# The high halves of the attention outputs: the same cast on another engine, at another place in the order

## What was changed

The cast that makes `h_hi` of a group moves from VectorE's `outputs` to ScalarE, as an activation Copy. There it stands in step s after `exps` of group s and ahead of `probs_out` of group s-1, and waits for the values of group s-2. VectorE's subtraction, which makes `h_lo`, keeps its place and waits for ScalarE's cast. The loop of ScalarE is one step longer. The addresses move to a helper, `output_tile`.

```diff
             def attention():
-                for s in range(n_groups + 1):
+                for s in range(n_groups + 2):
                     if s < n_groups:
                         exps(2 * s)
                         exps(2 * s + 1)
...
-                    if s:
+                    if s >= 2:
+                        act.wait_ge(av_done, s - 1)
+                        to, src = output_tile(s - 2)
+                        act.activation(h_hi[:, to[0], to[1]], src, ACT.Copy).then_inc(o_rounded, 1)
+                    if 0 <= s - 1 < n_groups:
                         probs_out(2 * s - 2)
                         probs_out(2 * s - 1)
...
             def outputs(g):
-                dve.wait_ge(av_done, g + 1)
...
-                dve.tensor_copy(h_hi[:, to[0], to[1]], src).then_inc(o_rounded, 1)
+                to, src = output_tile(g)
                 dve.wait_ge(o_rounded, g + 1)
                 dve.tensor_tensor(h_lo[:, to[0], to[1]], src, h_hi[:, to[0], to[1]].bitcast(F32), ALU.subtract)\
                     .then_inc(o_ready, 1)
```

More of the change, by code:

```diff
@@ L423, in value_rows, with output_tile @@
             return (v_tok, cache_v[0:TS, 4, :]) if mixer == "A" else (v_tok_b, v_new_b[0:TS, :])
+        def output_tile(g):
+            mixer, i, h = items[2 * g]
+            k0, src = 4 * (mixer == "B"), psum[:, 6 + g % 2, 0:P]
+            if i == "s":
+                return (slice(k0, k0 + 4), slice(TP, T)), src.rearrange("p (k t) -> p k t", k=4)
+            return (k0 + h // 2, slice(i * P, (i + 1) * P)), src
         def keys_of(i):
@@ L1921, in outputs @@
             def outputs(g):
-                mixer, i, h = items[2 * g]
-                k0 = 4 * (mixer == "B")
-                dve.wait_ge(av_done, g + 1)
[L1926 to L1929, removed]
-                dve.tensor_copy(h_hi[:, to[0], to[1]], src).then_inc(o_rounded, 1)
+                to, src = output_tile(g)
                 dve.wait_ge(o_rounded, g + 1)
```

## What the kernel has to compute

```python
def dsa_block(k, v, ki, rel_table, top_k, q_pos, q, qi, wi):      # group A
    ...
    logits = jnp.where((top_score > -jnp.inf)[:, :, None, :], logits, -jnp.inf)
    p = jax.nn.softmax(logits, axis=-1).astype(v.dtype)
    return jnp.einsum('bqhk,bqkhd->bqhd', p, v_sel)

def fox_block(k, v, f_k, q_pos, q, f_q):                          # group B
    ...
    p = jax.nn.softmax(logits, axis=-1).astype(v.dtype)
    return jnp.einsum('bhqs,bshd->bqhd', p, v)

def mixer_ab(h, w, past):
    ...
    o = jnp.concatenate([o_a.reshape(B, T, D_A), o_b.reshape(B, T, D_B)], axis=-1)
    y = o @ w['ab_w_out']
```

## Where the time went without the edit

| | before |
|---|---|
| median of 3 runs, us | 3540.44 (3539.93 to 3541.22) |
| profiled execution: its own time, us | 3542.26 |
| profiled execution: span, us | 3540.5 |
| mean granted TensorE clock over the span | 0.974 |
| busy over the span: TensorE, VectorE, ScalarE, GpSimd | 95%, 41%, 29%, 34% |
| busy from 962 to 1000 us (38 us): TensorE, VectorE, ScalarE, GpSimd, us | 31.79, 31.12, 20.80, 21.04 |
| granted clock from 890 to 920, 920 to 962, 962 to 1000 us | 0.81, 0.80, 0.95 |

### Its profile

The page is one execution under the profiler, slowest core; times in us unless marked ns, Lnnn a source line. Parts: engine busy times, 40 slices in busy tenths (PEclk is TensorE's granted clock), DMA queues, the critical chain, the costliest instruction groups (busy, mean ns, idle before and its releaser), DMA issues. The chain is left out here.

```text
span 3540.5 us, 62056 instructions
## 1 busy us (share of the span) xinstructions
PE 3347.6 (95%) x25728; PEld 3217.2 (91%) x25728; DVE 1463.2 (41%) x2491; ACT 1031.7 (29%) x1565; POOL 1189.1 (34%) x570
## 2 busy tenths in 40 slices
PE   6999999899898999999999999999888989999997
PEld 5999999789488999999899999888888878999997
DVE  6533535475745342433412122357466453111113
ACT  4222212532544122123322222344322143122122
POOL 2433444223532334333243343323300023343332
PEclk9999999999899999999999999999899999999998
DMA  6443444254113343443233333222300012222222
GB/s 225 143 161 123 168 136 132 65 129 134 49 44 123 120 145 119 128 137 100 82 97 107 97 99 113 74 66 76 77 1 1 1 60 66 90 87 85 89 84 71
DMA packets 114278, 345.51 MB, mean 98 GB/s; under 512 B 22881, under 2 KB 26465, under 8 KB 113881
## 3 DMA queue, kind: packets, MB, share of 16 engines
q1 hardware_dynamic: 71776, 257.20, 23.5%
q10 hardware_dynamic: 42362, 86.33, 7.7%
HBM read 334.70 MB, written 8.79 MB: 97 GB/s over the span
## 5 line engine op out<-in xcount | busy, mean ns | idle before, releaser
L556 POOL TENSOR_TENSOR w_lo<-raw,w_hi 128x1024 fp32r<-128x1024 f32 x456 | 1102.2, 2417 | 2220.0 <-ACT w_hi L1154 2220.0
L649 PE MATMUL psum<-h_hi,w_hi 128*128 128x272 f32 x5120 | 1488.3, 291 | 6.3 <-ACT spare L1524 4.3
L649 PE MATMUL psum<-h_hi,w_lo 128*128 128x272 f32 x5120 | 1484.0, 290 | 0.0
L649 PE MATMUL psum<-h_lo,w_hi 128*128 128x272 f32 x5120 | 1476.4, 288 | 0.0
L649 PEld LDWEIGHTS psum<-h_hi,w_hi 128*128 128x128 f32 x5120 | 966.1, 189 | 15.8 <-issue 15.6
L649 PEld LDWEIGHTS psum<-h_lo,w_hi 128*128 128x128 f32 x5120 | 967.7, 189 | 0.2 <-issue 0.2
L649 PEld LDWEIGHTS psum<-h_hi,w_lo 128*128 128x128 f32 x5120 | 965.5, 189 | 0.0
L1154 ACT ACTIVATE w_hi<-raw 128x1024 fp32r<-128x1024 f32 x464 | 490.3, 1057 | 847.9 <-DMA raw<-in_w_stream 838.6
L649 PE MATMUL psum<-hid_hi,w_hi 128*128 128x272 f32 x2048 | 593.4, 290 | 0.0
L649 PE MATMUL psum<-hid_hi,w_lo 128*128 128x272 f32 x2048 | 592.7, 289 | 0.0
L649 PE MATMUL psum<-hid_lo,w_hi 128*128 128x272 f32 x2048 | 589.6, 288 | 0.0
(11 more groups left out here) (278 smaller groups left out, 2715.6 us busy)
## 6 DMA issues: line engine op xcount, KB each, us to landing
raw<-in_w_stream SPq DMA_DIRECT2D x464, 512.0 KB, 3.6
arena<-in_ada_wt ACTq DMA_DIRECT2D x128, 512.0 KB, 3.6
arena<-in_ada_wt SPq DMA_DIRECT2D x10, 512.0 KB, 14.1
spare<-in_ada_nat SPq DMA_DIRECT2D x8, 384.0 KB, 13.5
x<-in_x_t SPq DMA_DIRECT2D x1, 2176.0 KB, 13.6
out_y_t<-x SPq DMA_DIRECT2D x1, 2176.0 KB, 7.0
arena<-rel_spread ACTq DMA_DIRECT2D x4, 512.0 KB, 9.0
arena<-fox_rows ACTq DMA_DIRECT2D x2, 1024.0 KB, 5.8
```

The lines of the kernel that those rows point to most:

```text
L556: pool.tensor_tensor(w_lo[:, s], raw[:, s], w_hi[:, s].bitcast(F32), ALU.subtract).then_inc(w_split, 1)
L649: mm = pe.matmul(psum[:, 2 * u + b, 0:HT], a[:, slot, w], m[:, k, t], start=(k == 0 and i == 0), stop=(k == KD - 1 and i == 2))
```

## Expected

It took VectorE to set the attention's pace. Short steps 6.5 us and long steps 14.4 us made 21 us; about 1 us added and some 3 us absorbed left about 19.5 us, giving 3560 us, range 3551 to 3569.

## Measured

New time over old: 1.0054, so slower.

The kernel after takes 3559.31 us (median of 4 runs, 3557.18 to 3569.54) where the kernel before takes 3540.83 us (4 runs, 3539.93 to 3542.16): a ratio of 1.0054, with a 95% interval of 1.0042 to 1.0066. It is slower by 18.5 us.

A forecast was written before the change was run, and what follows sets the result against it.

The forecast's parts named there:

- VectorE sets the pace in the attention: Attention with 512 keys: a group takes 3.49 us, with no idle time of VectorE between first row maxima.
- the shift: VectorE's subtraction waits for ScalarE's cast and begins later: 0.86 us with 512 keys, 0.54 us with 128.
- a step with short tiles: Attention: about 12 of the 34 groups' steps, each costing 0.54 us, 6.5 us in all.
- long ones: Attention: 18 of the 34 groups' steps, each costing about 0.8 us, 14.4 us in all.
- some 3 us of older waits: Attention: VectorE's waits for GpSimd's terms and for logits, some 3 us, are absorbed.
- the step in which ScalarE issues loads ahead of the cast: One attention step, where ScalarE's load issues come before its cast: adds about 1 us.
- nothing behind the attention gives time back: Behind the attention: no time is regained, since the output product waits for the last subtraction.
- 6.5 + 14.4 + 1 - 3 us: Attention: short steps, long steps, the step with load issues, less absorbed waits; said to leave about 19.5 us.
- The way to the other side: Attention: cast fits ScalarE's idle time, VectorE saves 0.32 us in 30 groups, about 3531 us; chance of faster 0.02.

## Review

### Why the prediction was right

In each step VectorE takes the two row maxima of a group (`row_max`), then makes `h_lo` of an older group by the subtraction, then normalises (`normal`); the period is the time from one group's first `row_max` to the next group's. The main cause of the outcome is a wait, not work: the cast left VectorE, but the subtraction that needs it stayed ahead of `normal` in VectorE's order, while ScalarE makes the cast only behind both exponents of the step, the second of which needs VectorE's second maximum. VectorE stands idle for 1.03 us in a step with 512 keys and waits 42.7 us in all for the cast, in place of 14.5 us for TensorE's values before. The attention stage grew from 126.82 to 143.53 us, and the kernel from 3540.83 to 3559.31 us. With the subtraction alone moved one step later, ScalarE doing the same work, the kernel took 3534.55 us; with nothing moved and only the wait for both exponents put into the kernel before, 3564.73 us. Both stand against 3540.64 us for the kernel before in the same runs.

- The prediction said that VectorE sets the pace in the attention, with no idle time in a 512-key step. Right: the delay of the subtraction there came out in the period, 0.85 us of shift as 0.86 us of period (3.49 to 4.35 us).
- It priced the shift at 0.86 us with 512 keys and 0.54 us with 128, from the place where ScalarE's copies began, a cast of 0.25 us and 0.06 us until VectorE sees it. The subtraction did start 0.85 and 0.54 us later; cast and notice took 0.30 us (994.15 to 994.45: 0.27 us of cast, 0.03 us behind it), where 0.31 us was assumed.
- It took 0.54 us as the cost of a step with short tiles and about 0.8 us for long ones. With 128 keys the period grew only from 2.14 to 2.51 us, 0.37 us, in the step that the price was read from, since the work between the subtraction and the next `row_max` took 0.17 us less (in a step of group A from 2.02 to 2.51 us). An undisturbed step with 256 keys grew by 0.69 us (2.43 to 3.12 us), so the mean of short tiles was about right, in part by luck. With 384 keys the period went from 2.97 us (976.01 to 978.98) to 3.73 us (988.30 to 992.03), 0.76 us more. In the four steps with 256 keys in group A it grew by 0.39 us each, in part because VectorE had waited for logits there (0.89 us in all) and that wait was hidden.
- It let some 3 us of older waits be absorbed. Within the attention the waits for GpSimd's terms, without the first long one, fell from 36.5 - 34.3 = 2.2 us to 33.2 - 32.9 = 0.3 us, and those for logits of prompt tiles from 2.5 to 1.9 us: 2.5 us.
- It gave about 1 us to the step in which ScalarE issues loads ahead of the cast. That step and the next took 8.60 us from `row_max` to `row_max` (959.13 to 967.73) against 6.82 us (952.43 to 959.25): 1.8 us more, of which some 0.5 us each is the common shift, so about 0.8 us.
- It said that nothing behind the attention gives time back, since the output product waits for the last subtraction. Only the half of that product that takes group B's outputs waits for it: in after the first matmul of the product began at 1024.26 us, and the last subtraction at 1024.68 us. The stretch behind the attention grew by 0.9 us all the same.
- Its terms, 6.5 + 14.4 + 1 - 3 us, add up to 18.9 us; it went on with about 19.5 us. The medians differ by 18.5 us and the two profiled stages by 16.71 us. TensorE's logits and values of the two sample tiles took 19.9 us in before and 18.0 us in after, by the granted clock (the last value products 4.76 us at 0.62 and 3.36 us at 1.00). The sum had no term for that; without these products the stage grew by 18.6 us.
- The way to the other side that it named, that VectorE keeps its 0.32 us per group and the kernel takes about 3531 us, needs another program order. With the subtraction one step later it took 3534.55 us; 0.13 us per 512-key step went to a wait for the first exponent, and waits for logits rose by 6.4 us.

The Trainium skill says in "Perfetto Trace Analysis", section "Optimizing Scalar/DVE Operations", that work may go to ScalarE when VectorE is saturated. This case's runs agree with the condition and show what it leaves open. With the same cast on ScalarE the kernel was 18.5 us slower behind both exponents, 40.5 us slower behind the copies too, the same within its interval between the exponents, and 6.1 us faster with the subtraction one step later. Only the order of cast and subtraction differed.

### What to carry to other kernels

Handing work to an engine with idle time did not help here, because the consumer on the full engine came up before the result. Before such a move look for where the helper's work stands in the other engine's program order, and what that engine waits for just ahead of it. Here ScalarE waited for the very engine it was to relieve, within one step. If the helper's place can't be moved, try the consumer one pipeline step later: here that took away the whole loss. And before a small gain is read from two profiles, compare the same products in both, since another clock can move the stage by as much.

### What the runs showed of the hardware that was not expected

Each of the groups A and B ends with one tile of sample queries. Its logits, the same 45 recorded matmuls, took 4.2 or 5.8 us in the windows below (4.5 or 6.1 us to the end of the last), by TensorE's granted clock. The windows of after around the tile of A and that of B (window: length, busy us of PE, PEld, DVE, ACT, POOL, granted clock, DMA share, GB/s):

```profile
935.20:941.00 5.80, 5.59 (x45) 3.54 (x46) 0.16 (x1) 0.00 (x0) 0.00 (x0) 0.71 0.01 3
1009.40:1013.60 4.20, 4.05 (x45) 3.04 (x46) 0.10 (x1) 0.00 (x0) 0.00 (x0) 1.00 0.00 0
```

And of before:

```profile
931.80:936.00 4.20, 4.05 (x45) 3.04 (x46) 0.10 (x1) 0.00 (x0) 0.00 (x0) 1.00 0.02 4
992.90:998.70 5.80, 5.59 (x45) 3.50 (x46) 0.15 (x1) 0.00 (x0) 0.20 (x1) 0.71 0.00 0
```

The slow tile is A's in after and B's in before, so it cancels in the stage, but it moves 1.6 us from the part of group B to that of group A. With the subtraction one step later both tiles were fast, with the wait alone both were slow (6.8 and 6.1 us). Within after's slow one the single matmuls show both levels: at 937.89 us one of 64 x 272 took 0.66 us, at 939.69 us 0.39 us, 1.2 and 2.4 GHz. Ahead of it TensorE had been busy 0.21 us of 3.5 us (931.90 to 935.40); but ahead of after's fast one it had been busy only 1.26 us of 4.4 us, ahead of before's slow one 1.85 us of 3.4 us, and ahead of before's fast one, hardly otherwise, 1.89 us of 3.5 us. What decides it stays open.

A 128 x 128 cast on ScalarE behind another instruction costs that engine less than its duration: it took 0.27 us, but the copy behind it started 0.15 us after it. The Trainium skill, "ScalarE: Activation LUTs", section "What ACT_TABLE_LOAD costs", says that successive activations overlap by about 93 ns. Here the overlap of these two is 0.12 us, somewhat more.
